# Two layout transfers in flight, x and y in six transfers per half, first v blocks tile by tile, Pool's subtraction on DVE

## The chip, the cores and the metric

The program runs on all 8 cores of one Trainium2 chip, two dies of four cores. Each core computes its own share of the frames with the same instructions and the same weights; no core waits for another. The metric is the device time of the slowest core in microseconds. Names: PE is the matrix engine (TensorE), DVE the vector engine, ACT the scalar engine, POOL the GpSimd engine, SP the engine that here only issues transfers. SP's transfers go through one hardware queue (q1), POOL's weight loads, which convert float32 to bf16 on the way, through one software queue (q0). Both queues run on the same 16 DMA engines of the core.

## The reference

Four layers over a prompt group (4 x 4096 frames) and a sample group (8 x 32 frames), width 1024. Each layer is `x += mixer(rmsnorm(x)); x += swiglu(rmsnorm(x))`, and a last rmsnorm ends it. Layers 0 and 2 mix with a gMLP unit, layers 1 and 3 with a Conformer convolution:

```python
def sgu_mixer(h, ...):                     # layers 0, 2
    z = gelu(h @ w_in + b_in); u, v = z[..., :3072], z[..., 3072:]
    v = layer_norm(v, ln_g, ln_b)
    mixed = einsum('hij,bcjhd->bcihd', ws, v in chunks of 128 frames) + b_s
    return (u * mixed) @ w_out + b_out, v

def conv_mixer(h, past, ...):              # layers 1, 3
    a = h @ w_pw1 + b_pw1
    glu = a[..., :1024] * sigmoid(a[..., 1024:])
    c = depthwise conv, width 31, causal, of concatenate([past, glu])
    c = silu(layer_norm(c, ln_g, ln_b))
    return c @ w_pw2 + b_pw2, last 30 rows of the conv input

def swiglu(h, w_gate, w_up, w_down):       # D_FF = 2816
    return (silu(h @ w_gate) * (h @ w_up)) @ w_down
```

## The kernel before

A core holds 2240 frames (2048 prompt frames, 160 that overlap with a neighbour's, 32 sample frames) and walks them in two halves, `st` 0 (1152 columns) and `st` 1 (1088 columns). Activations lie with channels on partitions: `xA` is [128, 8 channel chunks `kc`, columns], float32; `hA` is the normalised bf16 copy. Columns are cut into three tiles `tt` of up to 384. A half runs through all four layers before the next half begins, so the program has eight mixer stages and eight swiglu stages in a row.

The order on each engine is written out by hand; engines wait for each other by semaphores. `bank` deals the eight PSUM banks in turn, one for each accumulation group. `ring_load` on POOL fills one of three weight slots (`RING`) as soon as the last matmul of the load three before has ended. SP issues its transfers in program order: a transfer that waits for a semaphore holds up all that stand behind it.

**Start of a half** (`prog_sp` L1329, `act_square`, `pe_stats`, `act_rstd`, `dve_h`). x is loaded in 24 transfers, one for each tile and channel chunk. In the second half they come after all 24 result transfers (L1354) of the first. ACT squares x, PE sums the squares over channels with a matrix of ones, ACT makes the inverse root (a logarithm and an exponential), DVE writes h.

**v blocks** (`pe_sgu` L409, `act_sgu` L640, `dve_sgu` L848). v is computed in six blocks `nb` of 512 channels, and in each block for all 9 or 10 chunks of 128 frames: eight matmuls for a group, DVE adds a bias row from `BV` (L865, it waits for that block's bias transfer of `sp_bias` L1271), ACT applies gelu (L655), DVE takes statistics (L929). `VT` has three buffers between DVE and ACT.

**Convolution** (`pe_conv` L485). A first product and the gate (pw1, L501, L703, L993) give `GST`. The depthwise convolution is done on PE as a product over 4 phases x 32 channels, so the layout has to change: for each of eight chunks `kc`, `sp_glu` (L1317) writes the chunk to DRAM (`glu_by_phase`), and when it has landed `sp_conv_in` (L1325) reads it back in the other layout. In `sp_conv_out` (L1276) these 16 transfers come one pair after the other, and every write also waits for the write before it (one semaphore, `d_gi`). Then come, for each chunk, nine matmuls for each of four groups (L511), ACT's eviction into one of two `CO` buffers (L711), a write to DRAM (`conv_by_phase`, L1290) and a read back (`sp_conv_back`, L1301) into `CC`. ACT may fill a `CO` buffer again when the write from it has landed. Squares and bf16 copies of `CC` (L738, L1069) feed the LayerNorm sums (L555).

**LayerNorm and second product** (`act_conv` L720 to L730, `dve_conv` L1038 to L1054). For each tile ACT makes the mean and the inverse root, DVE subtracts the mean from each chunk (`dve_ln_sub` L1102) and multiplies (`dve_ln_mul` L1114), ACT applies silu (L768), PE multiplies by w_pw2 (L541). The mean of tile 2 is subtracted by POOL (`pool_ln_sub` L1190, L1199), between the weight loads for the first and the second block of swiglu.

## Time and profile before

| what | value |
|---|---|
| median of 3 runs | 3970.33 us (3969.1 to 4228.27) |
| the profiled execution | 3973.81 us |
| its span on the slowest core (core 1) | 3972.2 us |
| spans of all cores | 3952.2 to 3972.2 us |
| PE busy | 3673.9 us, 92% of the span |
| DVE, ACT, POOL busy | 1835.0, 1110.0, 408.1 us |
| mean granted clock of core 1 | 0.968 of full speed |

The span is the time from the first to the last instruction of a core; the profiled execution's time is 1.6 us more.  Busy times overlap between engines. All views below are of core 1.

### The profile page before, as it was taken

The page shows a single profiled execution, that of the slowest core. Times are in us where ns is not written, and L with a number is a line of the kernel's source. Part 1 is how long each engine was busy: PE and PEld are TensorE (multiplying, and loading weights), DVE is VectorE, ACT ScalarE, POOL GpSimd, SP SyncE. Part 2 cuts the span into 40 slices and gives each one's busy share as a digit, 9 for nine tenths or more (in the row PEclk, how much of TensorE's full clock was granted, in tenths as well). Part 3 has the DMA queues.
Part 4 walks back from the last instruction along what each step waited for, and adds up shares of the span by engine and source line. Part 5 has one row for each costly group of instructions (what it writes and reads, how often), then busy time and mean ns, then how long its engine had stood idle before and what let it go on. Part 6 is the DMA issues. An engine that isn't in the chain of part 4 may idle for free.

```text
span 3972.2 us, 66836 instructions; the slowest of 8 cores (3952.2 to 3972.2 us)
## 1 busy us (share of the span) xinstructions
PE 3673.9 (92%) x24040; PEld 2324.7 (59%) x24040; DVE 1835.0 (46%) x3447; ACT 1110.0 (28%) x2067; POOL 408.1 (10%) x424
## 2 busy tenths in 40 slices
PE   5999997799999999699699999959999999996999
PEld 2566665566466666466346666645664666664565
DVE  4875224621777215531387721435228873243522
ACT  3323111611423213521341221235114222123511
POOL 0001110111001111111000011101110001110110
PEclk9999998899999999899799999979999999998999
DMA  7455677566455567366734465774563555576455
GB/s 128 54 70 70 71 77 116 111 79 72 66 70 71 76 71 112 104 84 68 155 52 66 65 83 61 103 161 54 68 75 46 70 70 75 63 103 146 54 68 90
DMA packets 586605, 327.44 MB, mean 82 GB/s; under 512 B 195312, under 2 KB 576624, under 8 KB 586224
## 3 DMA queue, kind: packets, MB, share of 16 engines
q0 software_dynamic: 506432, 240.28, 50.1%
q1 hardware_dynamic: 79856, 82.89, 7.6%
q8 instruction: 205, 3.36, 0.4%
q14 instruction: 112, 0.92, 0.1%
HBM read 526.84 MB, written 36.54 MB: 142 GB/s over the span
## 4 chain that ended last, share of the span: by engine, by line
PE 80%; DMA 8%; DVE 5%; issue 3%; SPq 2%; ACT 2%; DVEq 0%; ACTq 0%
PE ps L575 32%; PE ps L588 16%; PE ps L423 9%; PE ps L481 8%; PE ps L456 7%; DMA glu_by_phase<-BIG 5%; PE ps L501 3%; PE ps L541 2%; DMA BIG<-conv_by_phase 2%; SPq L1342 1%; PE ps L402 1%; PE ps L467 1%; DVE BIG L879 1%; DMA conv_by_phase<-AUX 1%; DVE hA L834 1%
## 5 line engine op out<-in xcount | busy, mean ns | idle before, releaser
L575 PE MATMUL ps<-hA,RING 128*128 128x384 bf16 (+3 forms) x8448 | 1269.1, 313 | 0.0
L575 PEld LDWEIGHTS ps<-hA,RING 128*128 128x128 bf16 x8448 | 827.1, 98 | 439.2 <-issue 0.4
L1129 DVE TENSOR_TENSOR BIG<-ps,FT 128x384 bf16<-128x384 f32 (+2 forms) x528 | 276.7, 526 | 932.2 <-PE ps L575 929.9
L588 PE MATMUL ps<-BIG,RING 128*128 128x384 bf16 (+3 forms) x4224 | 636.3, 313 | 0.0
L588 PEld LDWEIGHTS ps<-BIG,RING 128*128 128x128 bf16 x4224 | 413.3, 98 | 218.9
L780 ACT ACTIVATE FT<-ps 128x384 f32<-128x384 f32 (+2 forms) x528 | 244.5, 465 | 978.8 <-PE ps L575 952.7
L423 PE MATMUL ps<-RING,hA 128*128 128x512 bf16 (+1 forms) x1776 | 392.8, 381 | 12.8 <-DVE hA L834 12.8
L481 PE MATMUL ps<-AUX,RING 128*128 128x384 bf16 (+3 forms) x2304 | 366.4, 322 | 30.4 <-DVE AUX L912 26.3
L613 ACT ACTIVATE SQ<-xA 128x384 bf16<-128x384 f32 (+3 forms) x432 | 196.4, 493 | 669.1 <-DVE xA L1144 534.9
L456 PE MATMUL ps<-hA,RING 128*128 128x384 bf16 (+3 forms) x2304 | 360.4, 314 | 0.2
L481 PEld LDWEIGHTS ps<-AUX,RING 128*128 128x128 bf16 x2304 | 230.1, 100 | 161.4 <-issue 42.8
L1144 DVE TENSOR_TENSOR xA<-ps,xA 128x384 f32<-128x384 f32 (+3 forms) x192 | 100.9, 525 | 463.7 <-PE ps L588 463.4
L423 PEld LDWEIGHTS ps<-RING,hA 128*128 128x128 bf16 (+1 forms) x1776 | 171.9, 98 | 230.0 <-issue 29.9
L679 ACT ACTIVATE AUX<-ps,PPS 128x384 bf16<-128x384 f32 (+3 forms) x288 | 157.6, 558 | 510.4 <-PE ps L456 509.4
L456 PEld LDWEIGHTS ps<-hA,RING 128*128 128x128 bf16 x2304 | 220.3, 98 | 115.5 <-issue 1.1
L834 DVE SCALAR_TENSOR_TENSOR hA<-xA,PPS,FT 128x384 bf16<-128x384 f32 (+3 forms) x384 | 198.6, 584 | 87.5 <-ACT FT L627 87.5
L501 PE MATMUL ps<-hA,RING 128*128 128x384 bf16 (+3 forms) x1536 | 232.5, 314 | 1.7 <-DVE BIG L993 1.7
L511 PE MATMUL ps<-BIG,AUX 128*128 128x256 bf16 (+1 forms) x1152 | 141.7, 286 | 92.6 <-ACT AUX L711 92.4
L501 PEld LDWEIGHTS ps<-hA,RING 128*128 128x128 bf16 x1536 | 150.1, 98 | 82.8 <-issue 2.4
L1186 POOL DMA_DIRECT2D RING<-ffn_w_gate x88 | 77.1, 876 | 1157.7 <-PE ps L575 826.2
L958 DVE SCALAR_TENSOR_TENSOR xA<-ps,xA 128x384 f32<-128x384 f32 (+3 forms) x288 | 149.0, 526 | 83.5 <-PE ps L481 79.0
L655 ACT ACTIVATE BIG<-AUX 128x512 bf16<-128x512 f32 (+1 forms) x210 | 131.3, 629 | 195.9 <-DVE AUX L865 195.5
(85 smaller groups left out, 2561.8 us busy)
## 6 DMA issues: line engine op xcount, KB each, us to landing
RING<-ffn_w_gate POOLq DMA_DIRECT2D x88, 512.0 KB, 6.8
RING<-ffn_w_up POOLq DMA_DIRECT2D x88, 512.0 KB, 8.8
RING<-ffn_w_down POOLq DMA_DIRECT2D x64, 704.0 KB, 7.9
RING<-sgu_w_in POOLq DMA_DIRECT2D x24, 1024.0 KB, 9.5
RING<-sgu_w_in POOLq DMA_DIRECT2D x48, 512.0 KB, 5.8
RING<-sgu_w_out POOLq DMA_DIRECT2D x32, 768.0 KB, 8.1
RING<-conv_w_pw POOLq DMA_DIRECT2D x32, 512.0 KB, 9.5
conv_by_phase<-AUX SPq DMA_DIRECT2D x16, 560.0 KB, 4.8
```

The costliest lines, as they stand in the source:

```text
L423: mm = e.matmul(ps[0:rows, b, :], lhsT=hA[:, kc, cc0:cc0 + rows], rhs=wv[:, kc, :], start=(kc == 0), stop=(kc == KC - 1))
L456: mm = e.matmul(ps[:, b, 0:n], lhsT=w[:, kc, off:off + 128], rhs=hA[:, kc, c0:c0 + n], start=(kc == 0), stop=(kc == KC - 1))
L481: mm = e.matmul(ps[:, b, 0:n], lhsT=w[:, kc, off:off + 128], rhs=UG[:, dc % NUG, c0:c0 + n], start=(kc == 0), stop=(kc == 5))
L501: mm = e.matmul(ps[:, b, 0:n], lhsT=w[:, kc, j * 128:(j + 1) * 128], rhs=hA[:, kc, c0:c0 + n], start=(kc == 0), stop=(kc == KC - 1))
L575: mm = e.matmul(ps[:, b, 0:n], lhsT=w[:, kc, j * 128:(j + 1) * 128], rhs=hA[:, kc, c0:c0 + n], start=(kc == 0), stop=(kc == KC - 1))
L588: mm = e.matmul(ps[:, b, 0:n], lhsT=w[:, kc, :], rhs=A_[:, kc, c0:c0 + n], start=(kc == 0), stop=(kc == 21))
L613: e.activation(out=SQ[:, tt % 2, kc, 0:n], in_=xA[:, kc, c0:c0 + n], func=AF.Square).then_inc(*c_sq.tick((st, site, tt, kc)))
L679: e.activation(out=UG[:, dc % NUG, c0:c0 + n], in_=ps[:, bank(key), 0:n], func=AF.Gelu_apprx_tanh, bias=pcol("binu", l * 24 + dc)).then_in ...
L780: e.activation(out=FT[:, 4 + c_gate.n % 2, 0:n], in_=ps[:, bank(key), 0:n], func=AF.Silu).then_inc(*c_gate.tick(key))
L834: e.scalar_tensor_tensor(out=YS[tt][:, kc, 0:n] if kind == "z" else hA[:, kc, c0:c0 + n], in0=xA[:, kc, c0:c0 + n], scalar=pcol(GAIN[kind] ...
L958: e.scalar_tensor_tensor(out=xA[:, m, c0:c0 + n], in0=ps[:, bank(key), 0:n], scalar=pcol("bout", l * 8 + m) if hd == 0 else 0.0, in1=xA[:, ...
L1129: e.tensor_tensor(out=A_[:, mc, c0:c0 + n], in0=ps[:, bank(key), 0:n], in1=FT[:, 4 + c_glu.n % 2, 0:n], op=ALU.mult).then_inc(*c_glu.tick( ...
```

## The change

- `sp_conv_out`: the write of a chunk is issued before the read of the chunk ahead of it, with two semaphores `d_gi[0..1]`, and a write waits for the write two before. The read of the last chunk comes after the first write of convolution results.
- POOL: the first weight load of swiglu after a convolution waits for the last LayerNorm square (`c_sq`). The subtraction `pool_ln_sub` is gone; DVE subtracts for tile 2.
- ACT in the convolution: each square comes one chunk later. The inverse root of a LayerNorm tile follows its mean at once; that of tile 2 comes after tile 0's silu. DVE multiplies tile 0 in turn with its subtractions.
- x and y go in six transfers per half, each of four channel chunks; x goes first of all on SP, and in the second half x of a tile follows the result of the same tile.
- Layer 0: blocks 0 and 1 of v are computed tile by tile (`v_order`); squares, sums, inverse root and h of tiles 1 and 2 stand between them. The masked W_s and the row sum move to block 2.

```diff
@@ sp_conv_out, sp_glu, sp_conv_in
-            for kc in range(4):
+            for kc in range(5):
                 sp_glu(e, st, l, kc)
-                sp_conv_in(e, st, l, kc)
+                if kc > 0:
+                    sp_conv_in(e, st, l, kc - 1)
             ...
-            for kc in range(4, KC):
+            for kc in range(5, KC):
                 sp_glu(e, st, l, kc)
-                sp_conv_in(e, st, l, kc)
+                sp_conv_in(e, st, l, kc - 1)
             for kc in range(KC):
                 ...
-                if kc > 0:
+                if kc == 0:
+                    sp_conv_in(e, st, l, KC - 1)
+                else:
                     sp_conv_back(e, st, l, kc - 1)
...
-            if kc > 0:
-                e.wait_ge(*d_gi.at((st, l, kc - 1)))
+            if kc > 1:
+                e.wait_ge(*d_gi[kc % 2].at((st, l, kc - 2)))
@@ prog_pool
-                        if layer % 2 == 1 and mb == 1:
-                            pool_ln_sub(e, st, l)
+                        if layer % 2 == 1 and mb == 0:
+                            e.wait_ge(*c_sq.at((st, ("ln", l), KC - 1)))
@@ act_conv
-                if gi % 4 == 3 and gi >= 11:
-                    act_conv_square(e, st, l, gi // 4 - 2)
+                if gi % 4 == 3 and gi >= 15:
+                    act_conv_square(e, st, l, gi // 4 - 3)
...
             act_ln_mean(e, st, l, 0)
+            act_ln_rstd(e, st, l, 0)
             act_ln_mean(e, st, l, 1)
-            act_ln_rstd(e, st, l, 0)
+            act_ln_rstd(e, st, l, 1)
             act_ln_mean(e, st, l, 2)
-            act_ln_rstd(e, st, l, 1)
+            act_silu(e, st, l, tiles, 0)
             act_ln_rstd(e, st, l, 2)
-            act_silu(e, st, l, tiles, 0)
@@ dve_conv
-            dve_ln_sub(e, st, l, 0, range(3, KC))
+            for m in range(KC):
+                dve_ln_mul(e, st, l, 0, (m,))
+                if m + 3 < KC:
+                    dve_ln_sub(e, st, l, 0, (m + 3,))
             dve_ln_var(e, st, l, 2)
-            dve_ln_mul(e, st, l, 0, range(KC))
...
-            dve_ln_mul(e, st, l, 2, range(KC))
+            for m in range(KC):
+                dve_ln_sub(e, st, l, 2, (m,))
+                dve_ln_mul(e, st, l, 2, (m,))
@@ new function; the loops over v of PE, ACT and DVE now run over it
+        def v_order(l, chunks):
+            out = []
+            first = 2 if l == 0 else 0
+            for tt in range(3 if first else 0):
+                here = [c for c in chunks if c[3] == tt]
+                out += [(nb, nb * len(here) + i) + c for nb in range(first) for i, c in enumerate(here)]
+            return out + [(nb, i) + c for nb in range(first, 6) for i, c in enumerate(chunks)]
@@ act_sgu
+                if l == 0 and nb < 2 and (tt, i) in ((0, 0), (1, 0)):
+                    for kc in range(KC):
+                        act_square(e, st, site, t_v, tt + 1, kc)
                 e.wait_ge(*c_vb.at(key))
                 ...
+                if l == 0 and nb < 2 and tt < 2 and i == 3:
+                    act_rstd(e, st, site, t_v, tt + 1)
@@ prog_sp: x ahead of the constants, in the second half behind the results of the same tile
+            for tt in range(3):
+                sp_x(e, 0, tt)
+                if tt == 0:
+                    e.dma_start(out=PPS[:], in_=pp_d).then_inc(*d_const[0].tick("pp"))
+                    e.dma_start(out=WSF[:, 0, 0:128], in_=same_d).then_inc(*d_const[2].tick("same"))
+                    sp_bias(e, 0, 0, 0)
             e.dma_start(out=MASK[:], in_=mask_d).then_inc(*d_const[1].tick("mask"))
...
```

The order in which each engine gets its instructions shows three places. Line numbers after the change are those of the changed file. First, SP in the first convolution, from the first write of a chunk on. Before (L1317 writes a chunk, L1325 reads it back, L1290 writes a convolved chunk, L1301 reads it):

```order
L1317 DMA glu_by_phase<-BIG 512x1x264
L1325 DMA BIG<-glu_by_phase 128x4x264
L1317 DMA glu_by_phase<-BIG 512x1x264
L1325 DMA BIG<-glu_by_phase 128x4x264
L1290 DMA conv_by_phase<-AUX 128x4x256 x2
```

That is the first two pairs of eight, and what follows the eighth. After (L1344 writes, L1353 reads, L1315 writes a convolved chunk, L1328 reads it):

```order
L1344 DMA glu_by_phase<-BIG 512x1x264 x2
L1353 DMA BIG<-glu_by_phase 128x4x264
L1344 DMA glu_by_phase<-BIG 512x1x264
L1353 DMA BIG<-glu_by_phase 128x4x264
L1315 DMA conv_by_phase<-AUX 128x4x256
L1353 DMA BIG<-glu_by_phase 128x4x264
L1315 DMA conv_by_phase<-AUX 128x4x256
L1328 DMA BIG<-conv_by_phase 128x4x256
```

Two writes now stand ahead of the first read, and the first write of results stands ahead of the last read. Second, SP at the start, up to the bias loads of v (`AUX<-binv`). Before:

```order
L1330 DMA PPS<-pp 128x376
L1331 DMA MASK<-mask 128x128
L1332 DMA WSF<-same 128x128
L1333 DMA FLAG<-flag 128x1
L1334 DMA PASTF<-pastT 128x512
L1342 DMA xA<-xT 128x384 x8
L1272 DMA AUX<-binv 128x512
L1342 DMA xA<-xT 128x384 x16
L1241 DMA WSF<-wsT 128x512
L1242 DMA BSB<-bs 128x512
L1272 DMA AUX<-binv 128x512 x5
```

After:

```order
L1297 DMA xA<-xT 128x4x384 x2
L1361 DMA PPS<-pp 128x376
L1362 DMA WSF<-same 128x128
L1285 DMA AUX<-binv 128x512
L1297 DMA xA<-xT 128x4x384 x4
L1364 DMA MASK<-mask 128x128
L1365 DMA FLAG<-flag 128x1
L1366 DMA PASTF<-pastT 128x512
L1254 DMA WSF<-wsT 128x512
L1255 DMA BSB<-bs 128x512
L1285 DMA AUX<-binv 128x512 x5
```

Tile 0 of x moves to the front; the bias of block 0 keeps its place behind it, and the biases of blocks 1 to 5 stay last. Third, ACT at the start after the change (L625 squares, L637 and L641 the inverse root, L676 gelu of v groups; a tile has three groups in each of blocks 0 and 1):

```order
L625 ACTIVATE SQ<-xA 128x384 x8
L637 ACTIVATE FT<-ps,EPS 128x384
L641 ACTIVATE FT<-FT 128x384
L625 ACTIVATE SQ<-xA 128x384 x8
L676 ACTIVATE BIG<-AUX 128x512 x4
L637 ACTIVATE FT<-ps,EPS 128x384
L641 ACTIVATE FT<-FT 128x384
L676 ACTIVATE BIG<-AUX 128x512 x2
L625 ACTIVATE SQ<-xA 128x384 x8
```

The inverse root of tile 1 stands behind the fourth gelu of tile 0, which is the first of block 1; on DVE the h of tile 1 stands in the same place. Before, all squares and inverse roots came ahead of the first gelu.

## Rows read from the trace of the kernel before

**Rows 1.** The page: span, and busy time, share, instructions of each engine.

```profile
span 3972.2 us, 66836 instructions; the slowest of 8 cores (3952.2 to 3972.2 us)
PE 3673.9 (92%) x24040; PEld 2324.7 (59%) x24040; DVE 1835.0 (46%) x3447; ACT 1110.0 (28%) x2067; POOL 408.1 (10%) x424
```

**Rows 2.** Waits of PE: engine, line, waited for: total us, times, longest.

```profile
PE ps L511 <- ACT AUX L711: 92.4, 9, 26.0
```

**Rows 3.** Waits of SP's queue, same columns.

```profile
SPq L82 <- DMA glu_by_phase<-BIG: 202.6, 32, 13.3
```

**Rows 4.** Timeline, first convolution: start, us, engine, line, operation, xcount, [idle before <-releaser].

```profile
649.13 15.94 PE L511 MATMUL ps<-BIG,AUX 128*128 128x256 bf16 x144
...
683.72 1.00 SPq L1290 DMA_DIRECT2D conv_by_phase<-AUX  x2
...
689.84 6.68 PE L511 MATMUL ps<-BIG,AUX 128*128 128x256 bf16 x36 [24.77 <-ACT AUX L711]
```

**Rows 5.** Windows: PE, PEld, DVE, ACT, POOL busy, PEclk, DMA share, GB/s.

```profile
649.10:726.10 77.00, 43.09 (x332) 33.49 (x329) 21.99 (x32) 22.02 (x42) 1.75 (x2) 0.80 0.72 159
1578.40:1640.60 62.20, 40.32 (x331) 32.22 (x328) 21.99 (x32) 21.79 (x41) 1.75 (x2) 0.86 0.73 186
2593.60:2672.00 78.40, 44.02 (x324) 32.37 (x321) 22.62 (x34) 21.83 (x41) 1.75 (x2) 0.80 0.75 169
3594.90:3665.50 70.60, 44.52 (x331) 32.90 (x328) 22.54 (x34) 22.90 (x41) 1.75 (x2) 0.83 0.77 183
777.00:995.00 218.00, 218.00 (x1514) 147.99 (x1513) 51.37 (x103) 38.45 (x84) 25.58 (x25) 1.00 0.66 76
...
701.00:719.00 18.00, 13.52 (x102) 10.11 (x100) 6.70 (x10) 8.79 (x17) 0.00 (x0) 0.91 0.90 253
```

**Rows 6.** Timeline, SP: last writes of convolution results in the four convolutions.

```profile
711.20 0.37 SPq L1290 DMA_DIRECT2D conv_by_phase<-AUX  x1
...
715.23 0.37 SPq L1290 DMA_DIRECT2D conv_by_phase<-AUX  x1
...
1632.67 0.37 SPq L1290 DMA_DIRECT2D conv_by_phase<-AUX  x1
...
2662.48 0.36 SPq L1290 DMA_DIRECT2D conv_by_phase<-AUX  x1
...
3657.75 0.36 SPq L1290 DMA_DIRECT2D conv_by_phase<-AUX  x1
```

**Rows 7.** Timeline, LayerNorm and second product of the first convolution.

```profile
730.50 9.09 POOL L1199 TENSOR_TENSOR BIG<-BIG,FT 128x384 f32<-128x384 f32 x8 [78.90 <-ACT FT L747]
...
737.41 1.28 ACT L768 ACT_TABLE_LOAD   x1
738.70 13.01 ACT L768 ACTIVATE hA<-BIG,PPS 128x256 bf16<-128x256 f32 x16
...
741.12 0.55 DVE L1102 TENSOR_TENSOR BIG<-BIG,FT 128x384 f32<-128x384 f32 x1
...
750.98 7.96 PE L541 MATMUL ps<-hA,RING 128*128 128x384 bf16 x48 [2.50 <-ACT hA L768]
```

**Rows 8.** Timeline, start of the program.

```profile
40.88 2.96 SPq L1272 DMA_DIRECT2D AUX<-binv  x5
...
59.49 13.98 PE L423 MATMUL ps<-RING,hA 128*128 128x512 bf16 x64
...
61.22 4.32 DVE L834 SCALAR_TENSOR_TENSOR hA<-xA,PPS,FT 128x384 bf16<-128x384 f32 x8 [1.47 <-ACT FT L627]
```

**Rows 9.** Transfers of the first 75 us: xcount, KB each, median us to landing.

```profile
AUX<-binv SPq DMA_DIRECT2D x6, 256.0 KB, 13.0
```

**Rows 10.** Timeline, start of the second half.

```profile
1955.45 4.92 SPq L1272 DMA_DIRECT2D AUX<-binv  x6
...
1971.11 15.91 PE L423 MATMUL ps<-RING,hA 128*128 128x512 bf16 x72
```

**Rows 11.** Timeline, end of the program.

```profile
3966.50 3.79 SPq L1354 DMA_DIRECT2D yT<-BIG  x8
```

More of the change, by code:

```diff
@@ L256, in build_program @@
         d_xi = [count("d_xi%d" % i, 16) for i in range(2)]
-        d_gi = count("d_glu_out", 16)
+        d_gi = [count("d_glu_out%d" % i, 16) for i in range(2)]
         d_cw = [count("d_conv_out%d" % i, 16) for i in range(2)]
@@ L412, in pe_sgu @@
             chunks = chunks_of(t_v, st)
-            for nb in range(6):
-                for i, (ci, cc0, rows, tt) in enumerate(chunks):
-                    if nb == 0 and i == 2:
-                        pe_stats(e, st, site, t_v, 2)
-                    key = ("v", st, l, nb, ci)
-                    b = wait_bank(e, key)
-                    s = wait_weights(e, ("wv", st, l, nb), key)
-                    wv = ring_view(s, 0, 8, 512)
-                    for kc in range(KC):
-                        e.wait_ge(*c_h.at((st, site, tt, kc)))
-                        mm = e.matmul(ps[0:rows, b, :], lhsT=hA[:, kc, cc0:cc0 + rows], rhs=wv[:, kc, :],
-                                      start=(kc == 0), stop=(kc == KC - 1))
-                    mm.then_inc(*c_mm.tick(key))
-                    if nb == 1 and i == 0:
-                        pe_rowsum(e, st, l)
+            if l == 0:
+                pe_stats(e, st, site, t_v, 0)
+            for nb, i, ci, cc0, rows, tt in v_order(l, chunks):
+                if l == 1 and nb == 0 and i == 2:
+                    pe_stats(e, st, site, t_v, 2)
+                key = ("v", st, l, nb, ci)
+                b = wait_bank(e, key)
+                s = wait_weights(e, ("wv", st, l, nb), key)
+                wv = ring_view(s, 0, 8, 512)
+                for kc in range(KC):
+                    e.wait_ge(*c_h.at((st, site, tt, kc)))
+                    mm = e.matmul(ps[0:rows, b, :], lhsT=hA[:, kc, cc0:cc0 + rows], rhs=wv[:, kc, :],
+                                  start=(kc == 0), stop=(kc == KC - 1))
+                mm.then_inc(*c_mm.tick(key))
+                if l == 0 and nb < 2 and tt < 2 and i == 3:
+                    pe_stats(e, st, site, t_v, tt + 1)
+                if nb == 2 and i == 0:
+                    pe_rowsum(e, st, l)
             for what, idx in SGU_ORDER:
@@ L799, in prog_act @@
         def prog_act(e):
[L800 to L802 removed]
+            e.wait_ge(*c_cst.at("ones"))
             for st in range(NST):
@@ L805, in prog_act @@
                 site, tiles = ("m", 0), plan[0][0]
-                for tt in range(3):
-                    for kc in range(KC):
-                        act_square(e, st, site, tiles, tt, kc)
-                    if tt > 0:
-                        act_rstd(e, st, site, tiles, tt - 1)
-                act_rstd(e, st, site, tiles, 2)
+                for kc in range(KC):
+                    act_square(e, st, site, tiles, 0, kc)
+                act_rstd(e, st, site, tiles, 0)
                 for layer in range(DEPTH):
@@ L850, in dve_sgu @@
             chunks = chunks_of(t_v, st)
-            groups = [(nb, i) + c for nb in range(6) for i, c in enumerate(chunks)]
+            groups = v_order(l, chunks)
             if (st, l) == (1, 0):
@@ L857, in dve_sgu @@
                 key = ("v", st, l, nb, ci)
+                if l == 0 and (nb, i) == (2, 0):
+                    dve_sgu_first(e, st, 0)
                 if i == 0 and nb in (3, 4):
@@ L869, in dve_sgu @@
                     dve_v_stats(e, st, l, groups[g - 2])
+                if l == 0 and nb < 2 and tt < 2 and i == 3:
+                    dve_h(e, st, ("m", 0), t_v, tt + 1, range(KC))
             for group in groups[-2:]:
```

112 lines of the change are left out of this document (52 added, 60 removed).

## The prediction

> **What bounds the kernel now.** I read the page first: PE is busy 92% of the span [rows 1], so a gain can only come from the 298 us in which it stands, or from stretches where it runs at half clock. The waits of PE put 92.4 us, its longest item, on the convolution's matmuls, in nine waits of up to 26.0 us [rows 2]. The convolution's waits name ACT's eviction, but ACT itself waits for a transfer: SP's own waits show 202.6 us in 32 waits, all 32 chunk writes of the four convolutions, each followed by its read [rows 3]. The timeline of the first convolution shows the mechanism. PE does 144 of 288 matmuls in 15.94 us, stands 24.77 us, and then needs 6.68 us for 36, where 4.0 would do at the first rate: it resumes at half clock [rows 4]. The first write of results leaves SP at 683.72, 30 us after its four groups were evicted, because it stands behind eight write and read pairs, each of which waits for its own landing. ACT has two result buffers, and without that write it cannot empty PSUM. The windows give all four convolutions, from the first convolution matmul to the landing of the last chunk read back: 77.0, 62.2, 78.4 and 70.6 us at a mean clock of 0.80 to 0.86 and a DMA share of 0.72 to 0.77 [rows 5]. The swiglu stages have no room: PE busy throughout at clock 1.00.
>
> **The convolutions.** With the pairs overlapped, chunks 0 to 5 are through by the end of pw1 or soon after, the swiglu weights (1 MB of software queue) no longer compete, and the first result write can leave after four groups. What then sets the pace? PE: 9 matmuls x 4 groups x 0.111 us (15.94/144) = 4.0 us a chunk in the first half, about 4.4 with 280 instead of 256 columns in the second. Transfers: one write and one read of results a chunk; the last two writes of the first convolution are 715.23 - 711.20 = 4.03 us apart [rows 6], in a stretch where the DMA engines are at 0.90 [rows 5]. The two agree, so I take 4.03 and 4.4 us. The new stretch is: time to the first result write, seven paces, and the tail from the last write to the last landing, which I keep as it is before (end of the window less the row of the last write): 10.9, 7.9, 9.5 and 7.7 us. To the first write: 4 groups and an eviction, 4.9 us, in the first half. In the second half SP first waits for all of pw1 and sends two state transfers of many small pieces, with chunks 5 to 7 behind them; I take 9 us, an estimate of half of what those transfers would need if they were as slow as the pairs now.
>
> - first: 4.9 + 28.2 + 10.9 = 44.0 instead of 77.0: -33.0
> - second: 4.9 + 28.2 + 7.9 = 41.0 instead of 62.2: -21.2
> - third: 9 + 30.8 + 9.5 = 49.3 instead of 78.4: -29.1
> - fourth: 9 + 30.8 + 7.7 = 47.5 instead of 70.6: -23.1
>
> Together -106. Bounds: PE's pace and a first write at 4.9 us everywhere add 8, so -114. At the other end the DMA engines decide (third rival): -50. I stay near the first, since row 6's pace was measured in the very transfers that remain. The first two chunk writes meet the same weight loads as now; that is before the stretch and hidden behind pw1. The Trainium skill, page "DMA: Bandwidth & Descriptors", section "Anatomy of one DMA", gives a transfer a fixed cost of about 2.0 us, most of it the receipt of the last write; hiding one such receipt for seven chunks in four convolutions would be 56 us, an estimate from that page, half of my term. The waits of rows 3 average 6.3 us, so much more than the receipt is hidden if the order is changed.
>
> POOL's new wait holds back only the first swiglu load. It is released when the last square is done, some 50 us ahead of the swiglu window (last landing 726.1, window from 777 [rows 5]); even behind the full queue of the start a transfer lands in 13.0 us [rows 9]: nothing. Behind it on POOL stand loads that wait for PE's second product in any case.
>
> **LayerNorm and second product.** POOL's eight subtractions take 9.09 us, DVE's cost 0.55 each, 4.4 for eight [rows 7]; they come between evictions of tiles 0 and 1, where DVE has that room. With mean and root of a tile next to each other and no POOL beside it, tile 0's first silu comes about 3.6 us earlier. But the root of tile 2 now stands between silu of tile 0 and of tile 1: two more table loads at 1.28 us [rows 7] and a logarithm and exponential of about 1.1. That is 3.7 us, so tile 1's silu ends where it did. PE then finishes tile 0 earlier and waits longer: before it waits 2.50 us and goes on [rows 7]; after, the first group of tile 1 is spread over some 7 us of silu. After 24.77 us of standing PE lost 2.7 us to half clock [rows 4]; I take 1.5 us a stage, +6. Bounds per stage: -3.6 (the earlier silu counts in full) and +4 (clock and a late eviction): -14 to +16.
>
> **Start of both halves.** The design lets PE do 6 groups for tile 0 and 6 for tile 1 while x still arrives; 12 groups x 1.75 us (13.98/8) = 21 us a half [rows 8]. I do not think it gets them. The order of ACT and DVE puts tile 1's inverse root and h behind the fourth group, which is the first of block 1, and DVE adds that group's bias first. The bias of block 1 is still the last but four of SP's transfers. It now leaves at 40.88 and takes about 13.0 us [rows 8, 9], so it lands near 54; the same bytes stand ahead of it in the same queue after the change, so it lands near 54 again. Then come the add, a gelu, a table load of 1.28, logarithm and exponential (2.4 us together, an estimate from half a microsecond for one [128x384] operation of rows 8), and h of 4.32 us: tile 1 has h at 62. Its four groups take 7.0 us, and the same chain of gelu, tables, root and h follows, 8 to 9 us with the squares of tile 2: the thirteenth group ends near 78. Now two groups are done at 59.49 and 1.75 us each follow: the thirteenth ends near 78.7. So 0. The second half is the same chain: bias loads leave SP from 1955.45 on [rows 10] and land 10 to 13 us later; x leaves perhaps 3 us earlier than now. The thirteenth group ends near 1990, against 1971.11 and 11 groups = 1990.4. Again 0. Bounds for each half: -21 (the bias does not bind) and +6 (it lands that much later).
>
> **The end.** Eight transfers of tile 2 leave 0.5 us apart as each h is ready [rows 11]; now four chunks leave together after the last h. The last transfer is four times as large: between 0 and +4 us, I take +2. Issuing fewer x transfers on SP saves nothing: SP waits for data there.
>
> **Sum.** -106 + 6 + 0 + 0 + 2 = -98, against the profiled execution's 3973.8 us: 3875.8. That execution is 3.5 us over the median, so I predict 3872 us.
>
> **Rivals.**
>
> 1. *The start does overlap* (bias not binding, both halves): a further 18 us each of the 21. For it: in a queue with fewer, larger transfers data may land sooner than I think. Against it: the order rows, and 13.0 us of queue ahead of the bias. 3872 - 36 = 3836.
> 2. *The chunks do not really overlap.* The read of a chunk stands behind the next chunk's write, which waits for DVE to finish that chunk, and chunks become ready in pairs; only the earlier first result write and the freed queue remain. Half the convolution term: 3872 + 53 = 3925.
> 3. *The 16 DMA engines bind.* They were at 0.72 to 0.77 while PE waited; overlapping can only fill the rest, up to 0.90, if the swiglu load just moves its contention elsewhere: 77.0 - 77.0 x 0.72/0.90 = 15.4, and 11.8, 13.1, 10.2 in the others. Together -50 instead of -106: 3928. For it: 0.90 in the steady part. Against it: each of the four windows holds POOL's two issues of a swiglu load (x2 [rows 5]), which the change holds back. The Trainium skill, same page, section "Issuing engines are not separate DMA queues", states this rule: whatever issues them, transfers end up interleaved on the same 16 DMA engines. The trace agrees, in that the share reaches 0.90 in the steady part.
> 4. *Slower: PE's clock.* Standing PE rests; a denser kernel may be granted less. PE is busy 3673.9 us, so a granted clock 2.6% lower in the dense stages takes back the 98 us, and 4% gives 3872 + 147 = 4019. For it: nothing but the mean of 0.968. Against it: the swiglu window holds 1.00 over 218 us [rows 5].
>
> **How the numbers follow.** A change of 2% is 79 us (about what a measurement here can tell from none): faster means under 3891. My forecast has 0.54, with its own range of 3850 to 3897; rival 1 has 0.14, rival 2 0.10, rival 3 0.18, rival 4 0.04. Faster: nearly all of the first case (0.50), rival 1, and a little of 2 and 3: 0.66. Slower by over 2%: half of rival 4, 0.02. The rest, 0.32, is within 2%. The range takes in rival 1's time and most of rivals 2 and 3: 3834 to 3926.
>
> **What would show it.** Right: no wait of PE of over 5 us between first and last convolution matmul; result writes of the first half 4.0 to 4.3 us apart from about 5 us after the first matmul; SP's waits for chunk landings well under 100 us; windows of 41 to 50 us for the four convolutions; v groups of tile 1 beginning only when the fourth bias add is done, near 57 us; silu of tile 1 ending as long after the last landing as now, with two more table loads. Wrong: the fourth add well ahead of 50 us (rival 1), result writes over 5 us apart at a DMA share of 0.9 (rival 3), a swiglu window below 1.00 in clock (rival 4), or a stretch that this text does not name becoming longer, a late swiglu weight above all.

## The result, and the profile after

| | before | after |
|---|---|---|
| median; in brackets the runs that compare | 3970.33 us (3969.10, 3970.33) | 3914.51 us (3907.52, 3911.87, 3917.14) |
| ratio, 95% interval | 1 | 0.9855 [0.9826, 0.9884] |
| profiled execution, its span | 3973.8, 3972.2 us (core 1) | 3911.87, 3910.3 us (core 3) |
| mean span of the eight cores | 3960.1 us | 3901.2 us |

Runs in which one die showed a lower granted clock are left out of every comparison, and of f1, whose profile has such a die, cores 0 to 3 alone are read. The change saves 56 us by the medians, 58 by the ratio and 59 by the mean spans, where 98 were forecast. That is 1.5%, under the 2% that I called faster. The time lies in the range (3834 to 3926), but outside the forecast's own 3850 to 3897, in the part that was taken in for rivals 2 and 3. The page, and the waits of PE and of SP's queue, of core 3 (columns as in [rows 1 to 3]):

```profile
span 3910.3 us, 66531 instructions; the slowest of 8 cores (3889.8 to 3910.3 us)
...
PE 3687.9 (94%) x24040; PEld 2325.0 (59%) x24040; DVE 1830.6 (47%) x3479; ACT 1131.5 (29%) x2083; POOL 370.7 (9%) x392
...
PE ps L553 <- ACT hA L793: 26.1, 22, 7.5
...
PE ps L523 <- ACT AUX L735: 24.3, 4, 11.0
...
SPq L82 <- DMA glu_by_phase<-BIG: 85.3, 20, 13.3
...
SPq L82 <- DMA conv_by_phase<-AUX: 62.5, 32, 3.9
```

PE's wait in the convolutions fell from 92.4 to 24.3 us, SP's wait for chunk landings from 202.6 to 85.3 [rows 2, 3]. Most of what PE still waits sits in the second half. Timeline of the first and of the third convolution, PE and SP:

```profile
652.10 15.94 PE L523 MATMUL ps<-BIG,AUX 128*128 128x256 bf16 x144
...
661.13 0.45 SPq L1315 DMA_DIRECT2D conv_by_phase<-AUX  x1
...
668.26 5.09 PE L523 MATMUL ps<-BIG,AUX 128*128 128x256 bf16 x45 [0.23 <-ACT AUX L735]
...
2556.09 17.38 PE L523 MATMUL ps<-BIG,AUX 128*128 128x280 bf16 x144
...
2558.42 0.39 SPq L1307 DMA_DIRECT2D convT<-AUX  x1
2558.85 0.57 SPq L1308 DMA_DIRECT2D convT<-AUX  x1
...
2577.19 0.52 SPq L1315 DMA_DIRECT2D conv_by_phase<-AUX  x1
...
2584.45 16.87 PE L523 MATMUL ps<-BIG,AUX 128*128 128x280 bf16 x117 [10.98 <-ACT AUX L735]
```

In the first convolution the first result write leaves 9 us after the first matmul and PE hardly stands. In the third SP sends the two state transfers (`convT`) at 2558.4, and the first result write leaves 21 us after the first matmul; PE stands 10.98 us. The transfers of that stretch (share of the 16 engines in tenths and GB/s, in 40 slices of 0.6 us), and of 2540 to 2580 the state (KB each, median us to landing):

```profile
DMA  0000037999999999999998959999997602599948
GB/s 0 0 0 0 0 49 109 91 4 16 21 20 14 15 24 31 38 46 26 23 27 35 46 35 73 77 114 205 160 157 239 231 0 30 119 307 359 195 60 175
DMA packets 3830, 1.90 MB, mean 79 GB/s; under 512 B 2160, under 2 KB 3443, under 8 KB 3827
...
convT<-AUX SPq DMA_DIRECT2D x2, 120.0 KB, 13.5
```

From 2561 to 2570 the engines are full and move 4 to 46 GB/s: 240 KB in some 2000 pieces under 512 B. The state lands at 2570.0 and 2574.2, and the chunk write that SP issues next, at 2559.5, lands at 2574.8. The windows (columns as in [rows 5]), the four convolutions and a swiglu stretch:

```profile
652.10:699.28 47.18, 40.19 (x331) 32.21 (x329) 22.07 (x32) 22.40 (x42) 0.00 (x0) 0.96 0.84 228
1548.39:1597.25 48.86, 40.71 (x331) 32.55 (x329) 22.08 (x32) 23.12 (x42) 0.00 (x0) 0.96 0.89 225
2556.09:2618.36 62.27, 44.99 (x332) 32.73 (x329) 22.62 (x35) 23.77 (x42) 0.00 (x0) 0.88 0.95 191
3542.29:3600.99 58.70, 43.88 (x331) 32.33 (x329) 22.97 (x37) 23.32 (x41) 0.00 (x0) 0.90 0.95 197
752.00:960.00 208.00, 208.00 (x1435) 140.25 (x1434) 49.53 (x100) 37.39 (x81) 24.71 (x24) 1.00 0.66 75
```

47 to 62 us instead of 62 to 78, at a granted clock of 0.88 to 0.96 instead of 0.80 to 0.86. POOL has no issue in any of them; before it had two in each.

LayerNorm, the two starts and the end:

```profile
701.02 0.89 POOL L1209 DMA_DIRECT2D RING<-ffn_w_gate  x1 [61.67 <-PE ps L567]
...
707.89 5.54 ACT L793 ACTIVATE hA<-BIG,PPS 128x256 bf16<-128x256 f32 x8
709.67 10.63 PE L553 MATMUL ps<-hA,RING 128*128 128x256 bf16 x66 [7.45 <-ACT hA L793]
...
717.29 7.81 ACT L793 ACTIVATE hA<-BIG,PPS 128x384 bf16<-128x384 f32 x8
...
721.50 0.32 PE L553 MATMUL ps<-hA,RING 128*128 128x384 bf16 x1 [0.61 <-ACT hA L793]
...
54.49 0.69 DVE L887 TENSOR_TENSOR AUX<-ps,AUX 128x512 f32<-128x512 f32 x1 [16.79 <-DMA AUX<-binv]
...
59.36 9.57 PE L433 MATMUL ps<-RING,hA 128*128 128x512 bf16 x32 [12.29 <-DVE hA L854]
...
1926.05 1.89 DVE L887 TENSOR_TENSOR AUX<-ps,AUX 128x512 f32<-128x512 f32 x3 [27.39 <-DMA AUX<-binv]
...
1934.66 10.57 PE L433 MATMUL ps<-RING,hA 128*128 128x512 bf16 x32 [8.72 <-DVE hA L854]
...
3904.75 2.22 SPq L1376 DMA_DIRECT2D yT<-BIG  x2
```

The first silu comes 8.6 us after the last landing (699.28) instead of 12.6 [rows 5, 7], and silu of tile 1 ends 25.8 us after it, where it ended 25.6 after it before. Tile 1's groups wait for silu, and both starts stand on a bias (`binv`), as forecast. The balance, each stage as the mean over the eight cores of its length between first matmuls (convolutions: to the last landing; start of the second half: from the last down product of the first on):

| part | forecast | measured |
|---|---|---|
| convolutions | -106 | -69.9 (280.2 to 210.3) |
| LayerNorm, second product | +6 | +4.0 |
| start of the program | 0 | +1.2 |
| start of the second half | 0 | +5.2 |
| end | +2 | +1.4 |
| sum | -98 | -58.1 (spans: -58.9) |

### The profile page after: what moved, and what is told of

Same layout as the page of the kernel before. It is cut to its first block, busy times and chain, and to the rows that moved or that the text cites. A ratio compares the mean times of both kernels' runs of the same rounds, so it can differ in the third digit from the quotient of the medians.

```text
span 3910.3 us, 66531 instructions; the slowest of 8 cores (3889.8 to 3910.3 us)
## 1 busy us (share of the span) xinstructions
PE 3687.9 (94%) x24040; PEld 2325.0 (59%) x24040; DVE 1830.6 (47%) x3479; ACT 1131.5 (29%) x2083; POOL 370.7 (9%) x392
## 4 chain that ended last, share of the span: by engine, by line
PE 83%; DMA 7%; DVE 5%; issue 2%; ACT 2%; SPq 1%; DVEq 0%; ACTq 0%
PE ps L587 32%; PE ps L600 16%; PE ps L433 9%; PE ps L493 8%; PE ps L468 7%; PE ps L513 4%; PE ps L553 3%; DMA glu_by_phase<-BIG 3%; DMA conv_by_phase<-AUX 2%; PE ps L411 1%; PE ps L479 1%; DVE BIG L903 1%; DVE hA L854 1%; DMA AUX<-binv 1%; DMA BIG<-conv_by_phase 1%
## 5 line engine op out<-in xcount | busy, mean ns | idle before, releaser
L433 PE MATMUL ps<-RING,hA 128*128 128x512 bf16 (+1 forms) x1776 | 406.9, 388 | 41.1 <-DVE hA L854 26.0
L625 ACT ACTIVATE SQ<-xA 128x384 bf16<-128x384 f32 (+3 forms) x432 | 193.3, 494 | 668.2 <-DVE xA L1170 534.4
L887 DVE TENSOR_TENSOR AUX<-ps,AUX 128x512 f32<-128x512 f32 (+1 forms) x222 | 151.7, 685 | 107.8 <-PE ps L433 62.3
L676 ACT ACTIVATE BIG<-AUX 128x512 bf16<-128x512 f32 (+1 forms) x210 | 130.7, 630 | 203.2 <-DVE AUX L887 203.1
L982 DVE SCALAR_TENSOR_TENSOR xA<-ps,xA 128x384 f32<-128x384 f32 (+3 forms) x288 | 148.7, 526 | 83.6 <-PE ps L493 79.2
```

The source lines that it names most:

```text
L433: mm = e.matmul(ps[0:rows, b, :], lhsT=hA[:, kc, cc0:cc0 + rows], rhs=wv[:, kc, :], start=(kc == 0), stop=(kc == KC - 1))
L625: e.activation(out=SQ[:, tt % 2, kc, 0:n], in_=xA[:, kc, c0:c0 + n], func=AF.Square).then_inc(*c_sq.tick((st, site, tt, kc)))
L887: e.tensor_tensor(out=VT[0:rows, g % 3, :], in0=ps[0:rows, bank(key), :], in1=BV[0:rows, nb * 512:(nb + 1) * 512], op=ALU.add).then_inc(*c ...
```

## The experiments

They ran in four sets, each on another chip and with the kernel before beside it: e1, e2, e3 and f1; c_after, u1, f2 and g1; c_before, u2, u3 and e4; u7, u8, u9 and g2. The kernel before took 3950 to 3959, 3952 to 3953, 3947 to 3949 and 3953 to 3965 us in them, under the 3970 of the result, so times are set against it as ratios, and stages against a control. The stretch of a convolution runs from its first matmul to the landing of the last chunk read back, each value a mean over the cores of a profile. Within it I read the time to the first result write, the pace (from one result write to the next) and the tail (from the last write to the last landing):

| kernel | first half | second half | sum | ratio |
|---|---|---|---|---|
| c_before | 65.0, 59.6 | 71.7, 68.3 | 264.6 | 1 |
| c_after | 44.7, 42.0 | 56.0, 53.7 | 196.3 | 0.9838 [0.9809, 0.9866] |
| u1 overlap undone | 55.1, 50.5 | 64.2, 60.6 | 230.4 | 0.9932 [0.9892, 0.9972] |
| u2 load not held | 52.9, 48.8 | 60.7, 58.9 | 221.3 | one run, 3913.7 against 3948 |
| u3 both undone | 63.5, 58.2 | 69.8, 66.3 | 257.8 | three runs, 3943 to 3948 against 3948 |
| u9 squares early | 48.3, 45.8 | 59.0, 57.6 | 210.7 | 0.9872 [0.9828, 0.9916] |
| e1 state last | 44.9, 41.9 | 47.6, 46.9 | 181.3 | 0.9837 [0.9777, 0.9897] |
| e2 first write | 44.3, 44.2 | 54.1, 52.3 | 194.8 | 0.9833 [0.9809, 0.9856] |
| e3 both | 45.0, 43.4 | 48.5, 46.8 | 183.7 | one run, 3885.1 against 3953 |
| e4 wait kept | 43.3, 43.5 | 48.9, 48.5 | 184.2 | one run, 3882.8 against 3948 |
| g1 combined | 45.8, 42.2 | 47.4, 46.7 | 182.1 | 0.9767 [0.9739, 0.9796] |

Kernels whose convolutions are those of c_after came to 196.7 (f1), 196.8 (f2), 199.3 (u7) and 199.3 us (u8), so that between sets some 3 us of stretches mean nothing.

**c_after**, the changed kernel again.

> The changed kernel once more, unaltered, beside the others of this set, so that each stage can be set against it on the same chip. Both theories: about 0.985 of the kernel before; no edit, so it tells only what the chip does to the convolutions' stretches (47 to 48 us in the first half, 57 to 58 in the second on the chip of the result).

The ratio is 0.9838. Before and after are both about 15 us of stretches shorter here than on the chip of the result (264.6 for 280.2, 196.3 for 210.3); the stages of c_before and c_after in which PE is busy throughout agree with those of the result to 0.2 us (the first swiglu product takes 160.6 us in each).

**u1**, each read again right behind its write, for all eight chunks, and the state transfers again behind four pairs:

```diff
-            for kc in range(5):
+            for kc in range(4):
                 sp_glu(e, st, l, kc)
-                if kc > 0:
-                    sp_conv_in(e, st, l, kc - 1)
+                sp_conv_in(e, st, l, kc)
...
```

> SP's order of the convolution as in the kernel before (each chunk's read right behind its write, so that SP waits for each landing; state transfers after four pairs); the rest as changed: LayerNorm on DVE, held swiglu load, start, six transfers. Theory (the gain is the overlap of the pairs): the first result write goes back to 26 to 35 us after the first matmul and the four stretches to 62 to 74 us; total +65 us (+50 to +75) against the changed kernel, and longest waits of SP on the chunk landings again. Rival (the gain comes from the freed DMA engines, that is from the held swiglu load, and the overlap hides little): stretches of about 55 to 60 us; total +20 us or less.

**u2**, POOL's wait out:

```diff
-                        if layer % 2 == 1 and mb == 0:
-                            e.wait_ge(*c_sq.at((st, ("ln", l), KC - 1)))
```

> POOL's wait for the last LayerNorm square ahead of the first swiglu load is taken out; the pairs still overlap. Theory A (the held load gains, since it keeps 2 MB of weights off the DMA engines while results go out): tails and paces grow, each stretch 4 to 8 us longer, total +16 to +32 us. Theory B (PE's pace binds once the pairs overlap, and the load costs nothing there): 0 to +4 us.

**u3**, both edits.

> Both undone: pairs one after the other as in the kernel before, and the swiglu load not held. Theory A (overlap and held load together are the gain): the stretches of the kernel before, 258 to 280 us in sum, total +55 to +65 us against the changed kernel, hence at the time of the kernel before within 5 us. Theory B (the held load is worth nothing): +32 us, as with the overlap undone alone; then a third part of the change, the squares of a chunk that ACT takes one chunk later, must hold the rest.

SP's waits of u1, the window of its first convolution (core 6), then that window and POOL's issues in u2 (core 4), and the window in the control (c_after, core 2):

```profile
SPq L82 <- DMA glu_by_phase<-BIG: 177.4, 32, 12.3
...
646.30:706.50 60.20, 41.48 (x331) 32.76 (x329) 21.98 (x32) 22.44 (x42) 0.00 (x0) 0.86 0.65 186
```

```profile
649.85:706.05 56.20, 41.44 (x331) 33.05 (x329) 21.94 (x32) 22.62 (x42) 1.75 (x2) 0.88 0.91 211
...
650.55 0.88 POOL L1209 DMA_DIRECT2D RING<-ffn_w_gate  x1 [13.45 <-PE ps L513]
651.43 0.88 POOL L1209 DMA_DIRECT2D RING<-ffn_w_up  x1
```

```profile
650.34:694.62 44.28, 38.70 (x332) 31.77 (x329) 22.07 (x32) 22.32 (x42) 0.00 (x0) 0.98 0.91 245
```

Neither theory of u1 holds alone. Without overlap the 32 waits are back, yet the stretches rise by 34 us, half of what was expected. With the load let go and the overlap kept (u2), they rise by 25 us. In the two windows shown the DMA share is 0.91 in both, but with the load the engines move 211 GB/s instead of 245, and for 12 us longer: theory A. With both undone the kernel takes as long as before. Counted from there, the overlap alone gives 36.5 us, the held load alone 27.4, both together 61.5: two gains of like size that nearly add up. u3 still lies 6.8 us under c_before, on the same chip. c_before's own expectation had said 232 us if the overlap was all of the gain in the stretches and about 260 if another part of the change gained too; it has 264.6.

**u9**, the squares where they stood before:

```diff
-                if gi % 4 == 3 and gi >= 15:
-                    act_conv_square(e, st, l, gi // 4 - 3)
-            act_conv_square(e, st, l, KC - 3)
+                if gi % 4 == 3 and gi >= 11:
+                    act_conv_square(e, st, l, gi // 4 - 2)
```

> ACT takes the square of a chunk after the evictions of the second chunk behind it, as in the kernel before, instead of the third. Theory (the square waits for a chunk to be read back, and the evictions behind it wait with it): paces of the result writes grow, last convolution matmul 1 to 3 us later, the four stretches 7 us longer in sum (+3 to +14). Rival (ACT has room there): 0 (within 2 us).

ACT's waits of u9, then of c_after:

```profile
ACT SQ L762 <- DMA BIG<-conv_by_phase: 41.5, 20, 5.0
```

```profile
ACT SQ L763 <- DMA BIG<-conv_by_phase: 13.5, 16, 1.5
```

The stretches are 11.4 us longer than in u8 of the same set (199.3 in sum): paces of 4.4 to 4.6 us between result writes, where u8 has 3.8 to 4.1. The square waits for a chunk to come back, and the evictions behind it on ACT wait too. The theory holds, near the upper bound expected. The prediction gave this edit no term. It is large enough for the 6.8 us between u3 and c_before; without the overlap it was not tried by itself.

**e1**, the state transfers behind the last chunk:

```diff
-            if st == 1:
-                e.wait_ge(*c_glu.at(("pd", st, l, KC - 1, 2)))
-                e.dma_start(out=convT[:, l, 0, :, :], ...)
-                e.dma_start(out=convT[:, l, 1, :, :], ...)
...
             sp_conv_back(e, st, l, KC - 1)
+            (the same four lines)
```

> The two state transfers of a second-half convolution leave SP after the last chunk has been read back, instead of ahead of chunks 5 to 7; nothing else moves. Theory (SP's order and the many small pieces of the state ahead in its queue set the first result write): in the second half the first result write comes 9 us after the first convolution matmul, as in the first half now, instead of 19.8; the two stretches fall from 57.5 to about 47 us; first-half convolutions stay at 48.5 and 46.8; total -22 us (-16 to -26) against the changed kernel's 3914.5. Rival (the 16 DMA engines bind): the same bytes in another order give 0 (within 4 us), since what the first write gains the later ones lose.

**e2**, the first write ahead of the last pairs:

```diff
-            for kc in range(5, KC):
-                sp_glu(e, st, l, kc)
-                sp_conv_in(e, st, l, kc - 1)
+            sp_glu(e, st, l, 5); sp_conv_in(e, st, l, 4); sp_glu(e, st, l, 6)
...
+                if kc < 3:
+                    sp_conv_in(e, st, l, kc + 5)
                 if kc == 0:
-                    sp_conv_in(e, st, l, KC - 1)
+                    sp_glu(e, st, l, KC - 1)
```

> The first result write stands on SP ahead of the last two chunk pairs (write 5, read 4, write 6, result 0, read 5, write 7, result 1, read 6, result 2, read 7 and so on); the state transfers stay where they are. Theory: in the first half the first result write comes 5 us after the first matmul instead of 9.2 and 8.9, stretches 4 us shorter each; in the second half it is issued near 5 to 6 us but lands behind the state transfers in the queue, so that the third result can be evicted some 7 us earlier and the stretch falls by 7 us each; total -22 us (-8 to -26). If the state transfers hold everything in the second half: -8. Rival (the DMA engines bind): paces grow by what the first write gains, total 0 (within 4 us).

**e3**, both.

> Both: state transfers last, and the first result write ahead of the last two chunk pairs. Theory: first result write near 5 us in all four convolutions, paces as now (3.9 to 4.0), stretches near 44 us; total -38 us (-28 to -44), near the 3872 us that were forecast. Rival (the DMA engines bind): 0 to -5 us, with paces of the results of over 4.5 us.

**e4**, as e1, with `e.wait_ge(*c_glu.at(("pd", st, l, KC - 1, 2)))` left where it was, ahead of chunk 5.

> The state transfers of the second half go last, but SP still waits for the end of the first product (the same wait as now) ahead of chunks 5 to 7. Theory (the many small pieces of the state in the queue cost the time): first result write near 7 us after the first matmul, last matmul near 34 to 35 us, the second-half stretches near 48 us; total -15 us against the changed kernel, as with the state last altogether. Rival (SP's wait, which holds back pairs 5 to 7, costs it): first write still near 11 to 15 us, stretches 52 us or more, total 0 to -5.

Third convolution of e1 (core 5), then of e4 (core 5), PE and the first result write:

```profile
2577.21 34.59 PE L523 MATMUL ps<-BIG,AUX 128*128 128x280 bf16 x288
...
2582.34 0.37 SPq L1311 DMA_DIRECT2D conv_by_phase<-AUX  x1
```

```profile
2543.66 22.76 PE L523 MATMUL ps<-BIG,AUX 128*128 128x280 bf16 x189
...
2552.60 0.37 SPq L1313 DMA_DIRECT2D conv_by_phase<-AUX  x1
```

With the state last, PE does its 288 matmuls in one go; in the second half the first write leaves at 5.1 us, earlier than the 9 expected, and the stretches are 47.6 and 46.9 us, the 47 expected. PE's own pace of 4.30 us a chunk now binds, so that the earlier write brings no more. The gain is 14.8 us against f1 of its own set, whose edit leaves the convolutions alone (15.1 against c_after), not 22, because the changed kernel's two stretches sum to 109.3 us on this chip and to 115.1 on that of the result. e4 keeps 12 of it although SP's wait stands where it stood, so sending the state ahead of the chunks is what costs; the 3 us that are left to SP's wait are within what sets differ by. No run sends the same bytes in larger pieces, so that the small size of the pieces is what makes them slow is not tested by itself. e2 gained nothing (194.8; f1 has 196.7): its first writes leave at 4.8, 4.8, 5.6 and 6.1 us, and the paces take it back, 4.1 in the first half, where PE binds, 5.3 and 5.2 in the second, where the writes still land behind the state. e3 comes to 183.7 us, 13.0 under f1 where 38 were expected, and no less than e1 with 181.3: with the state last, the earlier write adds nothing either. So a late first write has no price by itself; it costs only as far as it empties PE's work. The times of e1 as a whole scatter too much (3872 to 3909 us) to show 15 us; the stages show it, and so does g1.

**f1**, the bias of block 1 behind that of block 0 at the start, and out of its old place:

```diff
-                if not (first and nb == 0):
+                if not (first and nb < 2):
                     sp_bias(e, st, l, nb)
...
                     sp_bias(e, 0, 0, 0)
+                    sp_bias(e, 0, 0, 1)
```

> At the start of the program the bias of block 1 leaves SP right behind that of block 0 instead of behind x, the mask, the flag, the state, and the rows of the token mix; nothing else moves. Theory (bias 1 is what holds tile 1's groups at the start): it lands near 20 us instead of 54, the fourth bias add comes when its matmuls are done, near 39.6 instead of 54.5, tile 1's first matmul near 44 to 47 instead of 59.4; total -12 us (-8 to -15). Rival (x and weights arriving set the start, or the time is given back at the next weight block): tile 1 earlier, but the stage ends where it did, total 0 (within 3 us).

**f2**, second half: SP waits for tile 1's results and sends biases 0 and 1 ahead of x of tile 2, ACT's wait for the results goes behind the squares of tile 1, and DVE's wait is for tile 0's alone:

```diff
+                        if tt == 2:
...
+                            for a in range(2):
+                                e.wait_ge(*d_y[1, a].at(0))
+                            sp_bias(e, 1, 0, 0); sp_bias(e, 1, 0, 1)
                         sp_x(e, 1, tt)
...
```

> At the start of the second half the biases of blocks 0 and 1 leave SP as soon as the last result of tile 1 has landed (near 1901) instead of behind x, the rows of the token mix and the landing of tile 2's result (1916.8); ACT takes the squares of tile 1 ahead of its wait for the results, and DVE's first bias add waits for tile 0's results alone. Theory (tile 1's groups wait for the biases, by way of the fourth bias add): the first bias add comes near 1917 instead of 1926, tile 1's first matmul near 1924 instead of 1934.7; total -9 us (-4 to -12) against the changed kernel. Rival (the transfers of x and of the weights set that stretch): the adds come earlier but x of tile 2 later, total 0 (within 3 us).

f1's fourth bias add and tile 1's first matmul (core 0), then f2's first bias add and tile 1's first matmuls (core 3):

```profile
41.37 0.69 DVE L887 TENSOR_TENSOR AUX<-ps,AUX 128x512 f32<-128x512 f32 x1 [3.67 <-PE ps L433]
...
47.34 0.38 PE L433 MATMUL ps<-RING,hA 128*128 128x512 bf16 x1 [0.15 <-DVE hA L854]
```

```profile
1908.58 1.89 DVE L885 TENSOR_TENSOR AUX<-ps,AUX 128x512 f32<-128x512 f32 x3 [19.09 <-DMA AUX<-binv]
...
1916.82 9.87 PE L433 MATMUL ps<-RING,hA 128*128 128x512 bf16 x32 [9.45 <-DVE hA L853]
```

In f1 the add waits for PE, no longer for the bias; tile 1 starts at 47.3 instead of 59.4, and start and v together (from the program's start to the gate's second product) take 137.3 us where c_after takes 148.9: -11.6. In f2 the bias still sits 15 us in the queue (issued 1893.4); v takes 131.6 us, where c_after takes 136.6: -5.0, the low end of what was expected. The whole kernels show neither: f1 has one run, 3881.7 us against 3953, and f2 a ratio of 0.9830 [0.9788, 0.9872].

**u8**, v block by block with all squares, roots and h ahead, as before (`v_order` returns `[(nb, i) + c for nb in range(6) for i, c in enumerate(chunks)]`).

> The first v blocks again block by block, with the squares, roots and h of all three tiles ahead of them, as in the kernel before; the six transfers and SP's order as changed. Theory (tile by tile gains nothing, since the biases hold the fourth bias add in both): time to the second product of the gate 1.5 us shorter at the start and 1.5 us in the second half, total -3 us (0 to -6). Rival (tile by tile does gain, and the six transfers or SP's new order lose it): +10 us or more.

Ratio 0.9846 [0.9823, 0.9868]. Start and v: 149.2 us (u7 and u9 of the set 148.7); the second half from the last down product on: 228.2 (229.9, 230.7). Together -1.6: tile by tile gains nothing while the bias stands in its way. With the bias early the two together gave 11.6 us at the start; the early bias without tile by tile was not tried.

**u7**, LayerNorm with POOL's subtraction and the order of before.

> LayerNorm as in the kernel before: POOL subtracts tile 2's mean, ACT takes the means and roots of all tiles ahead of the first silu; the rest as changed. Theory (the forecast's +6, read as +4): landing to the second product 3.2 us later in the first half and 2.0 in the second, the second product 5 and 2.3 us shorter, total -4 us (-1 to -7). Rival (DVE's subtraction and the earlier silu are a gain that another wait hides): 0 to +8 us.

Ratio 0.9837 [0.9810, 0.9864]. The times cannot show 3 us, but the stages do. From the last landing to swiglu, four stages in sum, u7 takes 196.9 us, and 199.9 in u8 and u9 of the same set: -3.0, within the -1 to -7 of the theory. The second product begins 2.2 to 2.7 us later in the first half and 2.0 in the second, and is then shorter by some 3.6 and 2.3. The stretches are the same (199.3 in u7 and u8), so the new LayerNorm order costs some 3 us.

**g1**, e1, f1 and f2 together.

> Three edits together: state transfers last, bias of block 1 early at the start, biases 0 and 1 early in the second half. Theory (three separate waits): the sum, -20 for the state, -12 for the start and -9 for the second half: -41 us (-30 to -48) against the changed kernel, some 3873 us by the times of the result. Rival (the chip gives some of it back, in the clock or in DMA contention): less than -25.

**g2**, g1 with u7.

> The three repairs together (state transfers last, biases early at both starts) and LayerNorm as in the kernel before. Theory (the terms add up): 4 us under the combination with LayerNorm as changed (0.9767 of the kernel before), so 0.9757 of the kernel before, near 3857 us. Rival (LayerNorm as changed is the better one): 0.977 or more.

g1 took 3858.8 to 3861.2 us, ratio 0.9767, faster than both kernels: 28 us under c_after of its set by ratio, by stages 14.2 in the convolutions, 10.6 at the start and 4.9 in the second half. That lies between the theory (-30 to -48) and the rival (less than -25). Each stage gains what it gained by itself (15, 11.6, 5.0), so nothing was given back; two of the three terms were too large. g2 came at 0.9763 [0.9741, 0.9785]: the times show no difference from g1. By stages LayerNorm takes 197.4 us in it and 199.9 in g1.

## Why the prediction was wrong

**The step that failed is the time to the first result write, above all behind the state transfers.** The prediction put it at "4.9 us, in the first half" and, behind the state, "I take 9 us, an estimate of half of what those transfers would need if they were as slow as the pairs now". The means of the eight cores are 9.2 and 8.9 in the first half, 19.8 and 19.9 us in the second. The state was seen, but sized from the nearest rows of another kind, chunk pairs; those move pieces of 528 B and more, the state pieces of 120 B. The convolution term by its own parts:

| | forecast | measured | miss |
|---|---|---|---|
| to the first write, second half | 18 | 39.6 | +21.6 |
| to the first write, first half | 9.8 | 18.1 | +8.3 |
| seven paces, four stages | 118.0 | 111.2 | -6.8 |
| tails | 36.0 | 41.4 | +5.4 |
| stretches before | 288.2 | 280.2 | +8.0 |

The sum of the misses is 36.5 us, the difference between -106.4 and -69.9. The experiments price the first row at 12 (e4) to 15 us (e1): with an early write PE's pace, 4.30 us a chunk (forecast: 4.4), and longer tails take part of it back. With the state last, the second half's stretches come to 94.5 (e1) and 97.4 us (e4), where the forecast had 96.8 and the result has 115.1. The second row belongs in large part to the chip: on that of c_after the first writes leave at 7.1 and 5.0 us, and the first half's stretches sum to 86.7 us, where the forecast had 85.0 and the result has 95.3. What in the chip makes them so is open. The last row is a choice of mine: I read the stretches on the slowest core, which is slow in just these stretches; the mean of the eight is 8 us less.

**The term stood on one cause and had three.** The prediction gives the overlap and the load in one sentence (the weights "no longer compete"), prices them as one, sees POOL's wait only as a cost ("nothing"), and does not name the later squares. As the cost of the wait that was right: from the last landing to swiglu c_after takes 200.1 us with it and u2 200.4 without. But the held load alone is worth 27 us, the overlap alone 36, and the later squares 11 on top of both. The diff shows all three edits, and the two issues of POOL stood in every window of [rows 5]. The forecast pace of 4.0 us in the first half holds only with all of it: it is 4.8 with the load let go (u2) and 4.4 to 4.6 with the squares early (u9). The prediction had counted on the load being away, but not on the squares, so there the pace came out right by luck.

The prediction also said of the waits of rows 3, 6.3 us on average, that "much more than the receipt is hidden". The overlap alone gave 36 us, 1.3 for each of its 28 receipts. In the kernel before, four or five of the eight chunk writes of a convolution leave ahead of its first matmul, so that their waits are no part of the stretch. The Trainium skill, page "DMA: Bandwidth & Descriptors", section "Anatomy of one DMA", has the fixed cost of about 2.0 us from which the prediction estimated 56 us, and has it for transfers that GpSimd issues; these are SP's, and 36 us lie under that estimate. The Trainium skill, same page, section "Specifications", names 512 B as the least transfer for full rate. The third convolution's row, 4 to 46 GB/s at full engines with pieces of 120 B, agrees.

**Rivals.** The third (the 16 engines bind) gave 3928, 13 us off; its mechanism holds where the state goes out and where the swiglu load was, not in general, since e1 reaches PE's pace with the same bytes. The row of 0.90 that was given as agreement holds no weight load; that loads and layout transfers share the engines is shown by u2 (211 GB/s for 245). The second gave 3925, nearer still, for a reason that fails: result writes of the first convolution start 9 us after the first matmul, and SP's waits fell to 85 us. The first fails, by the very bias that was named: 54.49 and 59.36 us, where "near 57" stood. The fourth (its 147 us for a clock 4% lower is 153 by the working that gives 98 for 2.6%) fails: the granted clock is 1.00 in swiglu, as before, and 0.88 to 0.96 in the convolutions, above the 0.80 to 0.86 of before.

**Right:** LayerNorm (+6, measured +4, and u7 takes 3 of them back), the start (0, +1.2) with its cause, shown by f1, the end (+2, +1.4), the paces of the first half (4.03, measured 4.04 and 3.95), no late swiglu weight. The second half's start was off by 5 us. Biases and x land behind results there, 27.39 us of DVE's wait, and f2 wins 5.0 us by sending the biases earlier; but c_after takes 229.4 us for that stretch where the result takes 234.2, so most of the 5 us does not show on that chip.

## What to carry to other kernels

Before costing a new order of transfers, list what else the same 16 engines carry in that stretch and how large its pieces are: here 240 KB in 120-byte pieces held up what was issued behind them for more than 10 us, and moving them last lengthened nothing else in e3, e4 and g1. Price each edit of a stretch by itself, also those that look like mere consequences; here a held weight load and a later square were worth about as much as the overlap that the change was made for. Read stretches as a mean over cores, and ask of an order that works tile by tile which last, small transfer (here one bias row) it still stands behind.

## What the runs showed of the hardware

The two state transfers of 120 KB each kept the DMA engines full for 10 us at 4 to 46 GB/s, where slices with chunk transfers reached 300 and more. At the same DMA share of 0.91 the first convolution moved 245 GB/s without a weight load beside the layout transfers (c_after) and 211 with one (u2). And one kernel differs between chips by 18 us (c_before, mean span 3941.7 against 3960.1), 16 of them in the stretches that wait for transfers (264.6 against 280.2), while stages in which PE is busy throughout agree to 0.2 us.
